# Two-layer trunk step: the hand-over between the layers is reordered (early conversion of two weight units, tile 0's residual, normalisation in two parts)

## The chip, the cores and the metric

One core of a Trainium2 chip runs the whole program in one launch. The metric is device time in microseconds. The kernel before took 1678.09 us (median of 3 runs, 1678.04 to 1678.79).

## The reference, cut to what matters

Two groups of tokens go through two layers with shared weights: 256 latent tokens (two tiles of 128 rows) and 128 context tokens (one tile). The model width D is 1024.

```python
def trunk_layer(x, cond, lp_norm, lp_mix, lp_moe, ctx, lam_init):
    mod = jax.nn.silu(cond) @ w_mod_l + b_mod_l
    sh1, sc1, g1, sh2, sc2, g2 = jnp.split(mod[..., None, :], 6, axis=-1)
    h = rmsnorm(x, norm_mix_l) * (1.0 + sc1) + sh1
    y, new = mixer_sublayer(h, lp_mix, ctx, lam_init)     # h @ w_in first, then four mixers
    x = x + g1 * y
    h = rmsnorm(x, norm_ffn_l) * (1.0 + sc2) + sh2
    x = x + g2 * hier_moe(h, *lp_moe)                     # top-1 group, top-2 experts in it
    return x, new
```

After the second layer a last rmsnorm gives the outputs. All data is float32. `cond` differs between the two groups, so the latent tiles 0 and 1 have one set of shifts and scales and the context tile 2 another.

## The kernel before, in words

**Weights.** All weights come from HBM as units of 128 x 1024 floats (512 KB). SyncE (SP) issues their loads in order into the six slots of `raw`; a slot is loaded again once its last user has signalled. For a precise float32 product each unit is converted: ScalarE (ACT) writes a rounded high part `whi`, VectorE (DVE) or GpSimd (POOL) the rest `wlo = raw - whi`, into one of three places, and TensorE (PE) makes three products (L1391 to L1393). Activations are split in the same way, into `hhi` and `hlo`.

**Order.** `schedule()` writes one list of steps; each engine's program walks it and takes what is its own. So each engine runs its instructions strictly in the order in which its branch of the code was written, and waits on semaphores in that order.

**The end of a layer.** The experts run over seven row tiles of 24 units each; in the last one, DVE finishes with unit 23's `wlo`. SP's loads of the next layer's first six units (positions p = 0 to 5) wait, each for the `wlo` of one of the units 18 to 23. Position 0 is product unit 0, positions 1 to 4 are modulation blocks, position 5 is product unit 1. The last tile's result in the banks S goes through ACT to `yo` in two copies (L1326, L1327); PE sends its rows back to their tokens with a selection matrix (`back_to_tokens`, L1866) and adds the rows that earlier tiles left in `y_sorted`, which POOL gathered into `yacc`. DVE multiplies by the gate `gbc` and adds to `x`, tile by tile (the step `end`); each tile signals `layer_end`. PE fills its time with products that nobody reads (`keep_busy`).

**The begin of a layer** (the step `("norm", 0)`). ACT squares and sums each tile, POOL makes 1/root (`rstd`, L861 and L865; behind them in its order stands a `yo_free`, L966, that waits for the last product of the layer before), DVE or ACT scales the tile into `xn`, PE turns `xn` into columns (`columns`, L1411), DVE applies gain and shift (`probT`, L2045), ACT and DVE split into `hhi` and `hlo`, and product unit 0 begins on PE. ACT converts unit 0 here (L1005), DVE makes its `wlo`.

**x is saved.** The slot for the first projection, `Aq`, is the same memory as part of `x`. So SP writes `x` to `x_scratch` (L747) and ACT's first copy of `Aq` (L1134) waits for it. In SP's order this stands behind four loads for later modulation blocks (`late_home`, L733), two tables (L735, L736) and the loads that follow units 0 and 1 and the modulation blocks.

```python
if arg == "Aq" and t == 0:
    act.wait_ge(*x_saved.at(l, 0))
```

Of the kernel before, what the change touches and what calls it, by code (L numbers as in the profile page):

```python
# [102 lines left out]
BUSY_BEGIN, BUSY_END, BUSY_GEMM = 6, 20, 10  # L103
# [9 lines left out]
def schedule():  # L113
# [4 lines left out]
    def put(g, *steps):  # L118
        after[g] += steps
# [7 lines left out]
    put(0, ("dma", "stateC"))  # L127
    put(4, ("mgate",))
# [106 lines left out]
def tiles_of(s):  # L235

    cuts = [0] + [r[2] for r in SCHEDULE if r[0] == "rest" and r[1] == s[1]] + [TILES]
    n = cuts.index(s[2]) if s[0] == "rest" else 0
    return range(cuts[n], cuts[n + 1])

# [50 lines left out]
def program(nc, a, out, counts):  # L291
# [4 lines left out]
    with ctx:  # L296
# [201 lines left out]
        layer_end = sg("layer_end", credit=TILES)  # L498
        dve_ord, act_ord, pool_ord = sg("dve_ord"), sg("act_ord"), sg("pool_ord")
# [192 lines left out]
        def _(sp):  # L692
# [11 lines left out]
            for l in range(layers):  # L704
# [26 lines left out]
                sp.wait_ge(*layer_end.at(l, -1))  # L731
                for i in range(MQ):
# [5 lines left out]
                for s in SCHEDULE:  # L738
# [5 lines left out]
                    elif s == ("dma", "saveX"):  # L744
                        sp.wait_ge(tokens_in, 16 * TILES)
                        sp.wait_ge(*layer_end.at(l, -1))
# [231 lines left out]
        def _(act):  # L978
# [8 lines left out]
            for l in range(layers):  # L987
# [9 lines left out]

                def split(g):
# [41 lines left out]
                for s in SCHEDULE:  # L1040
                    if s[0] == "norm":
                        w = s[1]
                        if w:
                            need(*unit_done(NG - CONV + 1))
                            high(0, 1)
                        for t in range(TILES):
                            if w == 1:
# [15 lines left out]
                        split(0)  # L1063
# [6 lines left out]
                        act.wait_ge(*rstd_pool.at(l, 1))  # L1070
                        xn_act.of(nc.scalar.activation(xn[:, 1, :], x[:, 1, :], ACT.Copy, scale=st[:, 1:2]))
                        for c in range(KD):
                            act.wait_ge(*hf_dve.at(l, c))
                            hh_act.of(nc.scalar.activation(hhi[:, c, :], chunk(c), ACT.Copy))
                            if c == 3:
                                split(1)
                                late_rows(0)
# [216 lines left out]
                    elif s == ("experts",):  # L1294
                        def one_tile(i, last, first=False):
# [46 lines left out]
        def _(pe):  # L1342
# [26 lines left out]
            for l in range(layers):  # L1369
# [36 lines left out]
                def columns(c):  # L1406

                    b = FOUR[c % 4]
                    free(b)
                    for t in range(TILES):  # L1410
                        mm = nc.tensor.transpose((T if b[0] == "T" else S)[:, int(b[1]), t * P:(t + 1) * P],  # L1411
                                                 xn[:, t, c * P:(c + 1) * P], ident[:, :])
                    nt_pe.of(mm)
                    read[b] = (hf_dve, c)

                def late_turned(q):

                    columns(4 + 2 * q)
                    columns(5 + 2 * q)
# [1120 lines left out]
```

## Time and profile before

| what | us |
|---|---|
| median of 3 runs | 1678.09 |
| the profiled execution's own time | 1681.39 |
| its span, first to last instruction | 1679.8 |
| busy: PE / DVE / ACT / POOL | 1651.4 / 996.9 / 862.5 / 642.7 |

The span is one execution seen by the hardware profiler, which makes it some microseconds longer than the runs without it. Busy is the time in which an engine ran instructions of its own; for PE this includes the products that nobody reads.

### The profile page before, as it was taken

To read this page: it belongs to the slowest core of one execution; us is meant where nothing else is said; L and a number is where in the kernel's file an instruction comes from. 1 tells how busy PE (TensorE), PEld (TensorE's weight loads), DVE (VectorE), ACT (ScalarE), POOL (GpSimd) and SP (SyncE) were. 2 spreads that over 40 slices of the span, in tenths; PEclk is the share of its full clock that TensorE was granted. 3 is DMA by queue.
4 is the path that set the end of the run, shared out by engine and by line. 5 is a ranking of instruction groups with operands and counts; after the bars stand their busy time and mean duration, and the time that the engine had idled before them with its cause. 6 is when DMAs were issued, how large, how long until landed. Compare 5 with 4: busy or idle time off the path is not lost.

```text
span 1679.8 us, 26741 instructions
## 1 busy us (share of the span) xinstructions
PE 1651.4 (98%) x9997; PEld 1337.1 (80%) x9997; DVE 996.9 (59%) x1662; ACT 862.5 (51%) x1455; POOL 642.7 (38%) x408
## 2 busy tenths in 40 slices
PE   8999999999999999999999999999999999999998
PEld 7788887777888887777778888777778888877776
DVE  3137567564451179999860384765634503999997
ACT  2443344544443347888644343554445333588884
POOL 0644454335467711000125455543345766100002
PEclk9999999999999999999999999999999999999999
DMA  9723343353556569999865233333354564799994
GB/s 353 268 89 110 107 151 128 105 181 140 191 206 244 210 217 398 391 375 379 309 228 188 101 117 121 130 120 144 138 182 162 199 242 160 267 407 376 383 368 161
DMA packets 128112, 367.23 MB, mean 219 GB/s; under 512 B 12028, under 2 KB 42364, under 8 KB 128000
## 3 DMA queue, kind: packets, MB, share of 16 engines
q1 hardware_dynamic: 93872, 319.80, 51.7%
q10 hardware_dynamic: 27504, 21.74, 4.1%
q0 software_dynamic: 6624, 24.18, 3.8%
q8 instruction: 72, 1.18, 0.3%
q14 instruction: 40, 0.33, 0.1%
HBM read 341.71 MB, written 23.97 MB: 218 GB/s over the span
## 4 chain that ended last, share of the span: by engine, by line
PE 84%; DVE 8%; ACT 2%; issue 2%; DMA 2%; POOL 1%; SPq 1%; POOLq 0%; DVEq 0%; ACTq 0%
PE G L1391 20%; PE G L1393 19%; PE G L1392 19%; PE S L1391 3%; PE S L1393 3%; PE S L1392 3%; DVE wlo L1930 2%; DVE pA L1930 2%; PE T L1717 2%; PE O L1467 2%; PE O L1748 2%; PE S L1703 2%; DMA x_scratch<-pA 2%; DVE prob L1930 1%; PE T L1621 1%
## 5 line engine op out<-in xcount | busy, mean ns | idle before, releaser
L856 POOL TENSOR_TENSOR wlo<-raw,whi 128x1024 fp32r<-128x1024 f32 x198 | 489.0, 2475 | 558.1 <-ACT whi L1005 557.9
L1391 PE MATMUL G<-whi,hhi 128*128 128x512 f32 (+1 forms) x1440 | 578.4, 402 | 10.3 <-DVE wlo L1930 5.5
L1393 PE MATMUL G<-whi,hlo 128*128 128x512 f32 (+1 forms) x1440 | 558.3, 388 | 0.0
L1392 PE MATMUL G<-wlo,hhi 128*128 128x512 f32 (+1 forms) x1440 | 557.8, 387 | 0.0
L1391 PEld LDWEIGHTS G<-whi,hhi 128*128 128x128 f32 x1440 | 271.0, 188 | 85.6 <-issue 16.4
L1393 PEld LDWEIGHTS G<-whi,hlo 128*128 128x128 f32 x1440 | 270.8, 188 | 57.5
L1392 PEld LDWEIGHTS G<-wlo,hhi 128*128 128x128 f32 x1440 | 271.6, 189 | 46.8
L1005 ACT ACTIVATE whi<-raw 128x1024 fp32r<-128x1024 f32 x204 | 214.8, 1055 | 98.6 <-PE G L1393 66.5
L1930 DVE TENSOR_TENSOR wlo<-raw,whi 128x1024 fp32r<-128x1024 f32 x150 | 181.7, 1225 | 13.3 <-ACT whi L1013 9.2
L1013 ACT ACTIVATE whi<-raw 128x1024 fp32r<-128x1024 f32 x144 | 152.5, 1060 | 28.6 <-PE G L1393 16.5
L1930 DVE TENSOR_TENSOR wlo<-pA,whi 128x1024 fp32r<-128x1024 f32 x72 | 88.0, 1225 | 29.3 <-ACT whi L1013 24.5
L1013 ACT ACTIVATE whi<-pA 128x1024 fp32r<-128x1024 f32 x72 | 76.5, 1063 | 29.2 <-PE S L1393 15.2
L1930 DVE TENSOR_TENSOR wlo<-pB,whi 128x1024 fp32r<-128x1024 f32 x72 | 85.8, 1224 | 8.3 <-ACT whi L1013 7.8
L1232 ACT ACTIVATE prob<-prob,am 128x384 f32<-128x384 f32 x64 | 38.9, 609 | 99.5 <-DVE am L1930 53.2
L1013 ACT ACTIVATE whi<-pB 128x1024 fp32r<-128x1024 f32 x72 | 75.1, 1057 | 9.8 <-PE G L1393 8.8
L1391 PE MATMUL S<-whi,ehi 128*128 128x512 f32 x192 | 79.4, 413 | 0.1
L1391 PE MATMUL G<-whi,bhi 128*128 128x512 f32 x192 | 78.4, 408 | 0.0
L1393 PE MATMUL S<-whi,elo 128*128 128x512 f32 x192 | 75.2, 392 | 0.0
L1393 PE MATMUL G<-whi,blo 128*128 128x512 f32 x192 | 75.1, 391 | 0.0
L1392 PE MATMUL S<-wlo,ehi 128*128 128x512 f32 x192 | 75.1, 391 | 0.0
L1392 PE MATMUL G<-wlo,bhi 128*128 128x512 f32 x192 | 74.9, 390 | 0.0
L851 POOL TENSOR_TENSOR sink_col<-ones 128x1 f32<-128x1 f32 x26 | 15.0, 577 | 154.1 <-ACT yo L1329 77.2
(405 smaller groups left out, 2292.1 us busy)
## 6 DMA issues: line engine op xcount, KB each, us to landing
raw<-in_units SPq DMA_DIRECT2D x423, 512.0 KB, 5.1
pA<-in_units SPq DMA_DIRECT2D x78, 512.0 KB, 5.9
pB<-in_units SPq DMA_DIRECT2D x72, 512.0 KB, 6.1
h_sorted<-sig POOLq DMA_DIRECT2D x12, 514.0 KB, 6.4
hs<-h_sorted POOLq DMA_DIRECT2D x10, 514.0 KB, 7.3
y_sorted<-yo POOLq DMA_DIRECT2D x10, 512.0 KB, 6.9
bias<-in_nat_bias ACTq DMA_DIRECT2D x16, 256.0 KB, 3.4
pB<-rows_scratch ACTq DMA_DIRECT2D x8, 512.0 KB, 9.1
```

What stands on the lines that cost most here:

```text
L856: lo_done.of(nc.gpsimd.tensor_tensor(wlo[:, k, :], raw[:, POS_OF[g] % RAW, :], whi[:, k, :].bitcast(F32), ALU.subtract))
L1005: hi_done.of(nc.scalar.activation(whi[:, g % CONV, :], raw[:, p % RAW, :], ACT.Copy))
L1013: hi_done.of(nc.scalar.activation(whi[:, n % CONV, :], expert_raw(n), ACT.Copy))
L1232: e = nc.scalar.activation(prob[:, u % 2, m, lo:lo + w], src, ACT.Exp, bias=am[:, u % 2, i:i + 1], accum_out=am[:, u % 2, 4 + i:5 + i])
L1391: nc.tensor.matmul(dst, st_hi, mv_hi, start=start, stop=False)
L1392: nc.tensor.matmul(dst, st_hi, mv_lo, start=False, stop=False)
L1393: return nc.tensor.matmul(dst, st_lo, mv_hi, start=False, stop=stop)
L1467: mm = nc.tensor.matmul(O[32 * q:32 * q + 32, c0:c0 + P], cond[:, k, :], raw[:, MODPOS[j - MQ + 1 + q] % RAW, k * P:(k + 1) * P], start=(k ...
L1703: nc.tensor.matmul(S[:, m, 0:256], q, kT[r, kj, 0:256], start=True, stop=True)
L1717: mm = nc.tensor.transpose(T[:, m, b * P:(b + 1) * P], prob[:, u % 2, m, b * P:(b + 1) * P], ident[:, :])
L1748: mm = nc.tensor.matmul(O[64 * m:64 * m + 64, to], values(b, lo, 64), pr, **fl)
L1930: return V.tensor_tensor(o, i0, i1, op)
```

## The change

- In the last row tile of a layer that has a successor, ACT converts the next layer's product units 0 and 1 (`next_split`) ahead of the two `yo` copies. DVE makes unit 0's `wlo` and the first shift and gain columns (`first_gains`) at the start of the step `end`.
- In `end`, tile 0 takes `yacc * gbc` into `x` ahead of the wait for PE's product, which is then added on its own.
- In the norm step of both layers, ACT scales the tiles 0 and 1, PE turns the first four column blocks of these two alone, and the context tile is scaled by DVE and turned inside product unit 0, ahead of that unit's tile 1 (step `("ctx",)`), through the bank O.
- In the second layer `x` is saved right behind `layer_end`, ahead of the late loads.
- `keep_busy` at a layer's end: 20 products become 2; ahead of unit 0: 10 become 5.

```diff
-BUSY_BEGIN, BUSY_END, BUSY_GEMM = 6, 20, 10
+BUSY_BEGIN, BUSY_END, BUSY_GEMM = 6, 2, 5
+    put_inside(0, 1, ("ctx",))
...
+NORM4 = ("S0", "S1", "T1", "T0")
+LOW_ORDER = [(0, 0), (0, 1), (1, 0), (1, 1), (0, 2), (0, 3), (1, 2), (1, 3)]
+PART = (slice(0, 2 * P), slice(2 * P, 3 * P))
...
                 sp.wait_ge(*layer_end.at(l, -1))
+                if l > 0:
+                    x_saved.of(sp.dma_start(a["x_scratch"].rearrange("t p n -> p t n"), x))
                 for i in range(MQ):
                     lq_in.of(sp.dma_start(late_home[i], a["units"][bass.ds(l * NU + (RINGN + NEXT + i), 1), :, :]
...
-                    elif s == ("dma", "saveX"):
+                    elif s == ("dma", "saveX") and l == 0:
...
+                def next_split(g):
+                    p = POS_OF[g]
+                    w = w_in[p % RAW]
+                    act.wait_ge(w.handle, w.value(l + 1, p // RAW))
+                    act.wait_ge(*e_unit.in_tile(l, NT - 1, UT, UT - CONV + g))
+                    hi_done.of(nc.scalar.activation(whi[:, g % CONV, :], raw[:, p % RAW, :], ACT.Copy))
...
                         for t in range(TILES):
+                            if w == 0 and t == 2:
+                                scaled(0)
+                                scaled(1)
...
+                            if last and l + 1 < layers:
+                                next_split(0)
+                                next_split(1)
                             act.wait_ge(*e_unit.in_tile(l, i, UT, UT - 1))
                             act.wait_ge(*yo_free.in_tile(l, i, 1, -1))
                             if last:
...
+                def context_columns():
+                    free("O")
+                    for c in range(FULL):
+                        mm = nc.tensor.transpose(O[:, c * P:(c + 1) * P], xn[:, 2, c * P:(c + 1) * P], ident[:, :])
+                    nt_pe.of(mm)
+                    read["O"] = (hf_dve, column_part(1, FULL - 1))
...
                         keep_busy(S[:, 0, 0:P], BUSY_BEGIN)
-                        need(xn_dve, 1)
-                        need(xn_act, 0)
-                        for c in range(4):
-                            columns(c)
+                        need(xn_act, 1)
+                        for c in range(FULL):
+                            if NORM4[c] == "T0":
+                                pe.wait_ge(*layer_end.at(l, -1))
+                            columns(c, range(2))
                         keep_busy(G[:, 2, 0:P], BUSY_GEMM)
+                    elif s == ("ctx",):
+                        need(xn_dve, 0)
+                        context_columns()
...
-                                if c == 0 and t == 0:
-                                    need(hl_dve, kk)
+                                if c == 0 and t in (0, 2):
+                                    need(hl_dve, low_part(t // 2, kk))
...
                     elif s == ("end",):
+                        if l + 1 < layers:
+                            dve.wait_ge(*hi_done.at(l + 1, 0))
+                            lo_done.of(tt(wlo[:, 0, :], raw[:, POS_OF[0] % RAW, :], whi[:, 0, :].bitcast(F32), ALU.subtract))
+                            first_gains(l + 1)
                         dve.wait_ge(*g_in.at(l, 3))
                         dve.wait_ge(*m_out.at(l, 5))
+                        dve.wait_ge(*y_in[0].at(l, 0))
+                        own(tt(yacc[:, 0, :], yacc[:, 0, :], gbc[:, 0, :], ALU.mult))
+                        own(tt(x[:, 0, :], x[:, 0, :], yacc[:, 0, :], ALU.add))
                         for t in range(TILES):
...
-                            if t:
-                                own(*(tt(yacc[:, t, h], last_bank(t, hf), gbc[:, t // 2, h], ALU.mult)
-                                      for hf, h in enumerate(halves)))
-                            else:
-                                own(*(tt(yacc[:, t, h], yacc[:, t, h], last_bank(t, hf), ALU.add)
-                                      for hf, h in enumerate(halves)))
-                                own(tt(yacc[:, t, :], yacc[:, t, :], gbc[:, t // 2, :], ALU.mult))
+                            own(*(tt(yacc[:, t, h], last_bank(t, hf), gbc[:, t // 2, h], ALU.mult)
+                                  for hf, h in enumerate((slice(0, 512), slice(512, D)))))
                             layer_end.of(tt(x[:, t, :], x[:, t, :], yacc[:, t, :], ALU.add))
```

ACT, between the last expert unit of the first layer (`whi` of unit 23, its load counted by `w_in5`) and the columns of the second, before:

```order
L1013 ACTIVATE whi<-raw 128x1024 [waits e_unit,w_in5]
L1326 ACTIVATE yo<-S 128x512 [waits yo_free,e_unit]
L1327 ACTIVATE yo<-S 128x512
L1056 ACTIVATE prob,st<-pA 128x1024 [waits layer_end]
L1056 ACTIVATE probT,st<-pA 128x1024 [waits layer_end]
L1056 ACTIVATE sig,st<-pA 128x1024 [waits layer_end]
L1005 ACTIVATE whi<-raw 128x1024 [waits w_in0]
L1071 ACTIVATE pB<-pA,st 128x1024 [waits rstd_pool]
```

The same place now (L1047 is the conversion of an expert unit, L1030 is `next_split`, `pB` holds `xn`, `pA` holds `x`):

```order
L1047 ACTIVATE whi<-raw 128x1024 [waits e_unit,w_in5]
L1030 ACTIVATE whi<-raw 128x1024 [waits e_unit,w_in0]
L1030 ACTIVATE whi<-raw 128x1024 [waits e_unit,w_in5]
L1374 ACTIVATE yo<-S 128x512 [waits yo_free,e_unit]
L1375 ACTIVATE yo<-S 128x512
L1098 ACTIVATE prob,st<-pA 128x1024 [waits layer_end]
L1098 ACTIVATE probT,st<-pA 128x1024 [waits layer_end]
L1083 ACTIVATE pB<-pA,st 128x1024 [waits rstd_pool] x2
L1098 ACTIVATE sig,st<-pA 128x1024 [waits layer_end]
```

Two conversions now stand ahead of the `yo` copies, and the second of them has a wait for the load counted by `w_in5`, the next layer's position 5.

SP, behind the six loads of the next layer, before:

```order
L721 DMA raw<-in_units 128x1024 [waits e_lo] x6
L733 DMA pA<-in_units 128x1024 [waits layer_end]
L733 DMA pA<-in_units 128x1024 x2
L733 DMA pC<-in_units 128x1024
L735 DMA prow<-in_prow 128x930
L736 DMA small<-in_small 128x288
L721 DMA raw<-in_units 128x1024 [waits lo_done]
L721 DMA raw<-in_units 128x1024 [waits mod_pe] x4
L749 DMA cT<-in_state_C 128x8x128
L747 DMA x_scratch<-pA 128x3x1024 [waits layer_end,tokens_in]
```

And now:

```order
L746 DMA raw<-in_units 128x1024 [waits e_lo] x6
L758 DMA x_scratch<-pA 128x3x1024 [waits layer_end]
L760 DMA pA<-in_units 128x1024 x3
L760 DMA pC<-in_units 128x1024
L762 DMA prow<-in_prow 128x930
L763 DMA small<-in_small 128x288
L746 DMA raw<-in_units 128x1024 [waits lo_done]
L746 DMA raw<-in_units 128x1024 [waits mod_pe] x4
L775 DMA cT<-in_state_C 128x8x128
```

The write of `x` moved past seven loads and two tables, to the first place behind `layer_end`.

## Rows read from the trace of the kernel before

**Rows 1.** The page, part 1: busy us of each engine.

```profile
PE 1651.4 (98%) x9997; PEld 1337.1 (80%) x9997; DVE 996.9 (59%) x1662; ACT 862.5 (51%) x1455; POOL 642.7 (38%) x408
```

**Rows 2.** The chain of waits, 834 to 884: start, us, what held it.

```profile
836.18 1.83 PE G L1866 x4
838.13 1.30 DVE pA L1930 x2
...
845.63 1.24 DVE pA L1930
...
850.17 0.53 PE T L1411 x3
850.80 1.64 DVE probT L2045 x4
...
852.91 1.15 DVE wlo L1930
854.10 0.50 PE G L1391
...
864.23 13.81 DMA x_scratch<-pA
```

**Rows 3.** Timeline of PE: start, us, instruction, idle before it and its releaser.

```profile
835.16 1.02 PE L1871 MATMUL G<-pA,ident 128*128 128x512 f32 x2
...
842.98 1.02 PE L1866 MATMUL O<-yo,prob 128*128 128x512 f32 x2
843.84 5.97 PE L1448 MATMUL S<-ident 128*128 128x128 f32 x52
...
865.29 0.31 PE L1479 MATMUL O<-pA,cond 128*32 128x128 f32 x3
...
878.86 0.77 PE L1391 MATMUL G<-whi,hhi 128*128 128x512 f32 x1 [2.53 <-ACT pA L1134]
```

**Rows 4.** Timeline of ACT between the layers.

```profile
831.22 1.06 ACT L1013 ACTIVATE whi<-raw 128x1024 fp32r<-128x1024 f32 x1 [0.31 <-PE S L1393]
835.36 0.60 ACT L1326 ACTIVATE yo<-S 128x512 f32<-128x512 f32 x1 [3.08 <-PE S L1393]
...
848.90 1.13 ACT L1071 ACTIVATE pB<-pA,st 128x1024 f32<-128x1024 f32 x1
```

**Rows 5.** Timeline of SP's queue, 833 to 834.2.

```profile
833.57 0.33 SPq L721 DMA_DIRECT2D raw<-in_units  x1
```

**Rows 6.** DMA issues, 833 to 834.2: count, KB, us from issue to landing.

```profile
raw<-in_units SPq DMA_DIRECT2D x1, 512.0 KB, 5.4
```

**Rows 7.** Timeline of POOL between the layers.

```profile
844.09 0.36 POOL L966 TENSOR_TENSOR sink_col<-ones 128x1 f32<-128x1 f32 x1 [19.70 <-PE O L1866]
...
844.67 0.58 POOL L865 TENSOR_TENSOR st<-st,cval 128x1 f32<-128x1 f32 x1
...
846.99 0.95 POOL L865 TENSOR_TENSOR st<-st,cval 128x1 f32<-128x1 f32 x1
```

**Rows 8.** Timeline of DVE: the rest of a column block's split.

```profile
852.36 0.55 DVE L1930 TENSOR_TENSOR hlo<-probT,hhi 128x384 fp32r<-128x384 f32 x1
```

**Rows 9.** Stretches: us, busy of PE, PEld, DVE, ACT, POOL, PEclk, DMA share, GB/s.

```profile
50.00:51.50 1.50, 0.95 (x5) 0.45 (x3) 0.00 (x0) 0.10 (x1) 1.04 (x1) 1.00 0.99 404
51.50:53.00 1.50, 0.85 (x4) 0.75 (x5) 0.00 (x0) 1.50 (x3) 0.00 (x0) 1.00 0.83 259
...
878.59:882.00 3.41, 3.14 (x8) 2.49 (x9) 0.00 (x0) 3.00 (x5) 2.26 (x1) 0.50 0.18 71
```

**Rows 10.** Timeline of PE in the first layer.

```profile
52.15 0.47 PE L1391 MATMUL G<-whi,hhi 128*128 128x512 f32 x1 [1.19 <-ACT pA L1134]
```

**Rows 11.** DMA issues, 820 to 850.

```profile
small<-in_small SPq DMA_DIRECT2D x1, 144.0 KB, 7.5
```

**Rows 12.** Timeline of PE and DVE at the end of the program.

```profile
1667.91 1.02 PE L1866 MATMUL O<-yo,prob 128*128 128x512 f32 x2
...
1670.57 1.23 DVE L1930 TENSOR_TENSOR pA<-pA 128x1024 f32<-128x1024 f32 x1
```

More of the change, by code:

```diff
@@ L1068, in late_rows @@
                             mod_act.of(nc.scalar.activation(mrow[:, q * P:(q + 1) * P], O[:, 2 * q * P:(2 * q + 1) * P], ACT.Copy))
[L1070 to L1073, printed above, removed]
+                        for cn, part in enumerate(PART):
+                            for c in range(FULL):
+                                act.wait_ge(*hf_dve.at(l, column_part(cn, c)))
+                                hh_act.of(nc.scalar.activation(hhi[:, c, part], chunk(c)[:, part], ACT.Copy))
+                        if l == 0:
+                            split(1)
+                        late_rows(0)
+                        for c in range(FULL, KD):
+                            act.wait_ge(*hf_dve.at(l, column_part(1, c)))
                             hh_act.of(nc.scalar.activation(hhi[:, c, :], chunk(c), ACT.Copy))
-                            if c == 3:
-                                split(1)
-                                late_rows(0)
                             if c == 5:
@@ L2035, in _ @@
-                        gains(1, PC_NMIX, 0, NEXT // 2)
-                        for c in range(KD):
-                            dve.wait_ge(*nt_pe.at(l, c))
-                            if c > 3:
-                                need(hl_dve, c - 4)
+                        if l == 0:
+                            first_gains(l)
+                        for q in range(2):
+                            for cn in range(2):
+                                if (q, cn) == (0, 1):
+                                    if l == 0:
+                                        first_low(0)
+                                    dve.wait_ge(*rstd_pool.at(l, 2))
+                                    xn_dve.of(V.tensor_scalar(xn[:, 2, :], x[:, 2, :], st[:, 2:3], None, ALU.mult))
+                                    for c in (2, 3):
+                                        hf_dve.of(scaled(c, 0))
+                                if q == 0:
+                                    for c in (0, 1):
+                                        hf_dve.of(scaled(c, cn))
+                                elif cn == 0:
+                                    for c in (2, 3):
+                                        hf_dve.of(scaled(c, 1))
+                                for c in (2 * q, 2 * q + 1):
+                                    low(c, cn, PART[cn])
@@ L2048, in _ @@
-                            hf_dve.of(ins)
-                            if c == 1:
-                                low(0)
-                                first_low(0)
-                                low(1)
-                            elif c == 3:
-                                low(2)
-                                low(3)
-                                first_low(1)
-                            elif c > 3 and c % 2:
+                            scaled(c, 0)
+                            hf_dve.of(scaled(c, 1))
@@ L2058, in _ @@
+                            if c % 2:
                                 low(c - 1)
```

72 lines of the change are left out of this document (45 added, 27 removed).

## The prediction

> **What bounds the kernel now.** I read the page's busy times first, then the chain of waits over the hand-over between the layers, then each engine's timeline there, and last the DMA issues. PE is busy for 98% of the span [rows 1], but that counts products nobody reads, 52 records of them for 5.97 us between the layers [rows 3], so the share says nothing on the hand-over. The chain does: from 836.18 to 854.10 it leaves PE's useful work and runs through DVE's four-fold update, the square and root, `xn`, the column work and unit 0's `wlo` [rows 2]. These 18 us are what the change is about. Then the chain stays with PE until the write of `x` (issued at 864.23, 13.81 us to landing), for which PE stands still 2.53 us ahead of 878.86 [rows 2, 3]. Other places that the change touches: the first layer's begin, where PE waits 1.19 us for the same write [rows 10], and the program's end.
>
> I work on the profiled execution: 1681.39 us of its own, a span of 1679.8. The runs shown have a median of 1678.09, 3.30 less, so I carry my difference over to 1678.09 as it is.
>
> **Part 1: the two early conversions.** ACT runs in its written order, and the order now puts unit 1's conversion ahead of the `yo` copies. It waits for position 5's load. That load was issued at 833.57 [rows 5] and takes 5.4 us [rows 6], so it lands at 839.0; nothing in the change moves it, because it waits for unit 23's `wlo`, and that still stands ahead of the new instructions on DVE. Conversion 1.06 us [rows 4]: the first `yo` copy starts at 839.0 + 1.06 = 840.1 instead of 835.36 [rows 4], 4.7 us late. Unit 0's conversion costs nothing, because it runs in ACT's 3.08 us of idle time ahead of 835.36 [rows 4]; unit 1's had been in nobody's way where it stood.
>
> Behind the `yo` copy everything hangs by fixed distances: PE's last product of the layer ends at 842.98 + 1.02 = 844.0 [rows 3], so it would end at 848.7. But PE now has nothing to do from 836.2 (its first product, 835.16 + 1.02, needs no `yo`) [rows 3] until 840.7, 4.5 us. After the idle 2.53 us ahead of 878.86 the granted clock stood at 0.50, that is 1.2 GHz, from 878.59 to 882.00 [rows 3, 9]; in the 1.19 us of the first layer it stayed at 1.00 [rows 9, 10]. 3.14 us of busy time at half clock [rows 9] are 1.57 us lost. I take one such stretch: last product at 850.3. From both sides: no loss, 848.7; two stretches, 851.9.
>
> The Trainium skill says the same of such waits (TensorE: Matmul & The Clock Gate, section "HAM oscillation — how this bites in real kernels"): a wait for a DMA lets the clock fall, and the next tile starts cold. The trace agrees, as the row of 0.50 shows. For the load, the skill's fit of 2.0 us plus bytes over 436 GB/s (DMA: Bandwidth & Descriptors, section "Anatomy of one DMA — SWDGE (gpsimd) path") would give an estimate of 3.2 us for 512 KB instead of the 5.4 of the trace, and by it the `yo` copies would be 2.5 us late, not 4.7, and my sum 2.2 us lower; the measured time is of this very load, so it decides.
>
> **Part 2: tile 0 ahead of its sums.** For tile 0, DVE had two sums, a product and an addition, 838.13 to 841.94 (1.30 + 1.24 + 1.24, with handings); now two half products and the addition, 1.30 + 1.24 = 2.55. The early product and addition lie in DVE's idle time ahead of the products. This takes 1.25 us off a chain bound by DVE. But tile 2 needs PE's last product, and that ends at 844.0 before, with DVE's own turn at tile 2 only 0.3 us later (its last addition starts at 845.63, behind a 1.30 pair) [rows 2]. So the gain at tile 2 is 0.2 to 0.3 us, the rest is waiting for PE. At the hand-over tile 2 now ends at 850.3 + 0.13 + 2.55 = 853.0.
>
> **Part 3: norm in two parts.** POOL's roots stand behind the `yo_free` that waits for the last product [rows 7], so tile 0's root does not get earlier than that: from 844.0 to the end of its root is 844.67 + 0.58 - 844.0 = 1.25, so 851.5. Tile 1's root then falls under DVE's addition for tile 2 (851.7 to 853.0). Beside such DVE work the same instruction took 0.95 instead of 0.58 [rows 7]; free of it, the root would end at 852.3, held until the addition is over and 0.4 more at 853.4. I take 853.3, by the held row. ACT's scaling 1.13 [rows 4] to 854.4, PE's first turn at 854.6, two turns instead of three: 0.63 - 0.11 = 0.52 (850.17 to 850.80 were 0.63 for three) [rows 2], so DVE begins at 855.1.
>
> From there to product unit 0 took 854.10 - 850.80 = 3.30 before, with unit 0's `wlo` in it [rows 2]. Now it is a block of 256 columns (estimate 0.54, a third of the 1.64 for four [rows 2]), its high part on ACT (estimate 0.45) and its low part (estimate 0.42, from 0.55 for 384 columns [rows 8]), with handings 1.5. Unit 0 starts at 856.6, 2.5 us later than before. Bounds: 854.0 (no cold clock, root free), and 858.2 (two cold stretches).
>
> Turning the context tile inside unit 0 is work that stood ahead of it: four turns, 0.5 us, now on PE's path. Its inputs come in time: the third root ends near 857, DVE's scaling and the turn fall beside unit 0's 12 products on the latent tiles. Fewer idle products (8 instead of 26) leave PE idle from about 852.1 to 854.6, 2.5 us, as long as the wait that cost a cold stretch [rows 3]; it may or may not, so half of 1.57: 0.8.
>
> **Part 4: x saved early.** Written right behind tile 2 at 853.0, it has about 22 us until ACT's first copy of `Aq`. So the 2.53 us go, and the cold 1.57 behind them: 4.1 gained. What is late next is the `wlo` of the fourth unit from POOL, by about 0.2. Cost: the late loads stand behind 1.57 MB more. Their last took 7.5 us from issue [rows 11]; at the 404 GB/s of a full queue [rows 9] the write adds 3.9, so the tables land near 853 + 3 + 7.5 + 3.9 - 2 = 865. PE's first use of a late load was at 865.29 [rows 3] and is now at 865.3 + 2.5 + 0.5 + 0.8 = 869.1. Hidden, with some 4 us to spare.
>
> **Part 5: both ends.** In the first layer unit 0 starts some 0.4 us earlier, but PE then waits for the write of `x`, which comes from a queue at 404 GB/s and a DMA share of 0.99 [rows 9], full since the start. Nothing gained, 0.3 at best. At the program's end tile 2 waits for a product that ends at 1667.91 + 1.02 = 1668.93 and would be done at 1668.93 + 0.13 + 2.55 = 1671.6, instead of 1670.57 + 1.23 = 1671.8 [rows 12]: 0.2 gained.
>
> **The sum.** +2.5 (unit 0 starts later) + 0.5 (context turns) + 0.8 (second cold stretch) - 4.1 + 0.2 (the write's wait, less what follows it) - 0.2 (end) = -0.3, and with half of the first layer's chance -0.4. That is 1681.39 - 0.4 = 1681.0 profiled, 1677.7 as a median. The two big terms cancel: what the earlier write gives, the late `yo` copies take.
>
> **The rivals.**
>
> *The load does not hold ACT.* If position 5 were there in time, `yo` would start at 835.4, tile 2 end at 846.7, tile 1's root at 847.1, DVE's columns begin at 848.9 and unit 0 at 850.4, 3.7 earlier. Sum: -3.7 + 0.5 - 3.9 - 0.2 = -7.3, so 1670.8. For it: ACT's idle 3.08 us look like room for both conversions. Against it: room of 3.08 us ends at 835.36, and the load lands at 839.0.
>
> *The late loads become the bound.* If the write of `x` takes its 13.81 us again [rows 2] and the late loads land 7.5 behind it, they land at 853.0 + 13.8 + 7.5 = 874.3; PE waits 5.2 us at 869.1 and falls cold once more, 1.57. Sum: -0.4 + 6.8 = +6.4, so 1684.5. It decides from a landing later than 869.1, 16 us behind tile 2. Against it: the 13.81 had six loads queued ahead of the write, and now it is first.
>
> *The cold clock costs less.* Without the first stretch and with a free root unit 0 starts at 854.0: -2.6 and -0.8 against my sum, 1674.3. That is the lower edge of the likeliest case, and two stretches and a second full one, +1.6 + 0.8, 1680.1, its upper one.
>
> **How the numbers follow.** The likeliest case, 1677.7 with 1674.3 to 1680.1 around it: 0.74. The load not holding ACT: 0.10. The late loads as the bound: 0.11. Others, 0.05, spread over both sides. A range of 1673.5 to 1681.2 holds the likeliest case and leaves out most of the two rivals. This kernel's measurement can tell 0.2%, 3.4 us, from no change. Faster by more: 0.10 and a part of the likeliest case's lower edge, 0.17. Slower by more: 0.12. Within: 0.71.
>
> **What would show it.** In the changed kernel's trace: ACT's second early conversion should wait for a DMA until about 839, and the first `yo` copy start near 840; PE should stand idle some 4.5 us behind its first product at the end of the first layer, with a granted clock of 0.50 near it; unit 0 should start 2 to 3 us later than 854.10; the wait of PE for the write of `x` should be gone from the second layer and still be there in the first. I am wrong if `yo` starts at 835 or if PE waits for a late load.

## The result, and the profile after

The changed kernel takes 1683.48 us, the median of 9 runs (1681.28 to 1685.87), against 1678.09 of the kernel before beside it (9 runs, 1676.72 to 1680.26). The ratio is 1.003, 95% interval 1.0022 to 1.0038: slower by 0.3%, where I had said no change, and outside my range. The profiled execution of the changed kernel took 1681.74 us with a span of 1679.8, the same span as that of before; six of its eight other runs are longer than the profiled one, and all nine runs of the kernel before are shorter than the 1681.39 of its own profiled execution. That is the first hint at the error.

The busy time of PE, part 1 of the page, against [rows 1]:

```profile
PE 1641.2 (98%) x9905; PEld 1324.9 (79%) x9905; DVE 1000.4 (60%) x1670; ACT 866.7 (52%) x1465; POOL 640.8 (38%) x408
```

It is 10 us shorter in the same span, and 92 instructions fewer: the kernel lost products that nobody reads, not work, so here too the share says nothing.

The hand-over between the layers came out as forecast. The timeline of ACT (start, us, instruction, idle time before it and its releaser), against [rows 4]:

```profile
832.63 1.07 ACT L1030 ACTIVATE whi<-raw 128x1024 fp32r<-128x1024 f32 x1 [0.32 <-PE S L1441]
839.55 1.06 ACT L1030 ACTIVATE whi<-raw 128x1024 fp32r<-128x1024 f32 x1 [5.85 <-DMA raw<-in_units]
840.51 0.58 ACT L1374 ACTIVATE yo<-S 128x512 f32<-128x512 f32 x1
```

Unit 1's conversion holds ACT for 5.85 us until its load is there, and the first `yo` copy starts at 840.51 (forecast 840.1) instead of 835.36. The timeline of PE, against [rows 3]:

```profile
835.20 1.02 PE L1930 MATMUL G<-pA,ident 128*128 128x512 f32 x2
841.14 3.68 PE L1925 MATMUL G<-yo,prob 128*128 128x512 f32 x4 [4.92 <-ACT yo L1374]
...
849.81 1.02 PE L1925 MATMUL O<-yo,prob 128*128 128x512 f32 x2
850.67 1.95 PE L1503 MATMUL S<-ident 128*128 128x128 f32 x16
854.18 0.66 PE L1459 MATMUL S<-ident,pB 128*128 128x128 f32 x4 [1.56 <-ACT pB L1083]
...
856.26 0.47 PE L1439 MATMUL G<-whi,hhi 128*128 128x512 f32 x1
```

PE stands idle 4.92 us (forecast 4.5), its last product ends at 850.83 (850.3), unit 0 starts at 856.26 (856.6). Three stretches there (us, busy of PE, PEld, DVE, ACT, POOL, granted clock, DMA share, GB/s), against [rows 9]:

```profile
836.00:840.00 4.00, 0.22 (x1) 0.00 (x0) 1.93 (x2) 0.45 (x1) 0.00 (x0) 1.00 0.39 152
841.30:844.60 3.30, 3.30 (x4) 1.27 (x5) 0.00 (x0) 0.28 (x1) 0.00 (x0) 0.50 0.00 0
...
853.00:856.00 3.00, 1.82 (x16) 1.82 (x17) 1.80 (x4) 2.90 (x6) 0.68 (x2) 1.00 0.54 217
```

Behind the long wait the clock stands at 1.2 GHz for 3.41 us (841.27 to 844.68); behind the short one of 1.56 us at 852.6 it does not fall. POOL's roots, against [rows 7]:

```profile
850.92 0.19 POOL L992 TENSOR_TENSOR sink_col<-ones 128x1 f32<-128x1 f32 x1 [26.51 <-PE O L1925]
...
852.14 0.55 POOL L891 TENSOR_TENSOR st<-st,cval 128x1 f32<-128x1 f32 x1
```

The second row is tile 1's root. It took 0.55 beside DVE's addition (852.26 to 853.49), so the 0.95 that I had taken was too long. What I had not seen is in SP's queue and in ACT some 15 us later. SP's timeline, then ACT's:

```profile
853.51 0.38 SPq L758 DMA_DIRECT2D x_scratch<-pA  x1
...
859.05 5.77 SPq L746 DMA_DIRECT2D raw<-in_units  x5
```

```profile
869.33 1.06 ACT L1039 ACTIVATE whi<-raw 128x1024 fp32r<-128x1024 f32 x1 [2.49 <-DMA raw<-in_units]
```

The first of these five loads is unit 2's. It stands behind the write of `x`, takes 10.3 us from issue to landing (the view of DMA issues), and ACT waits 2.49 us for it. The chain of waits, against [rows 2], runs through this load to the fourth product unit, the one that [rows 3] has at 878.86:

```profile
852.26 1.24 DVE pA L1989
853.51 0.38 SPq L758
...
859.05 10.26 DMA raw<-in_units
869.33 1.07 ACT whi L1039
...
871.96 2.28 DVE acol L1989
...
879.20 2.39 POOL wlo L882
881.64 0.50 PE G L1439
```

Unit 0 is not on this chain: it goes from DVE's last addition straight into SP's queue, where the write, the late loads and the tables take 5.54 us to issue ahead of unit 2's load (853.51 to 859.05). PE's waits on the way to the fourth unit are 0.76, 0.44 and 0.76 us. One link comes with the lateness: DVE's `acol` took 2.28 us while POOL's `wlo` ran (871.82 to 874.22). In after_swap (below), where the two do not meet, it took 0.16.

PE's wait for the write itself is gone from the second layer and stays in the first (1.33 us ahead of 53.00).

### The profile page after: what moved, and what is told of

The parts are those of the page before. It is cut to its first block, busy times and chain, and to the rows that moved or that the text cites. A ratio compares the mean times of both kernels' runs of the same rounds, so it can differ in the third digit from the quotient of the medians.

```text
span 1679.8 us, 26577 instructions
## 1 busy us (share of the span) xinstructions
PE 1641.2 (98%) x9905; PEld 1324.9 (79%) x9905; DVE 1000.4 (60%) x1670; ACT 866.7 (52%) x1465; POOL 640.8 (38%) x408
## 4 chain that ended last, share of the span: by engine, by line
PE 83%; DVE 8%; ACT 3%; DMA 3%; issue 2%; POOL 1%; SPq 1%; POOLq 0%; ACTq 0%; DVEq 0%
PE G L1439 20%; PE G L1441 19%; PE G L1440 19%; PE S L1439 3%; PE S L1441 3%; PE S L1440 3%; DVE wlo L1989 2%; PE T L1776 2%; PE O L1522 2%; PE O L1807 2%; DVE pA L1989 2%; PE S L1762 2%; DVE prob L1989 1%; ACT whi L1047 1%; DMA raw<-in_units 1%
## 5 line engine op out<-in xcount | busy, mean ns | idle before, releaser
L1047 ACT ACTIVATE whi<-raw 128x1024 fp32r<-128x1024 f32 x144 | 152.4, 1060 | 28.5 <-PE G L1441 16.3
L1047 ACT ACTIVATE whi<-pA 128x1024 fp32r<-128x1024 f32 x72 | 76.5, 1063 | 29.3 <-PE S L1441 15.3
L1047 ACT ACTIVATE whi<-pB 128x1024 fp32r<-128x1024 f32 x72 | 75.1, 1056 | 10.1 <-PE G L1441 9.1
```

The lines of the kernel that those rows point to most:

```text
L1047: hi_done.of(nc.scalar.activation(whi[:, n % CONV, :], expert_raw(n), ACT.Copy))
```

## The experiments

Twelve runs were made, ten of edited kernels and two of the unchanged ones, in three groups, each beside the kernel before on the same chip (medians there 1678.47, 1678.52 and 1677.84). The ratios are the record's and not the quotients of the two medians (for before_save that would be 0.9991). The record names no chip for the changed kernel's 1683.48, so differences from it "by the medians" may go across chips. Theory A: the late `yo` copies carry the slowdown, as my sum had them, and the gains that were to pay for them are smaller than I had said. Rivals: B, the idle products that were taken out; D, the other parts of the change; C and Q came up on the way, with S and N as their opposites. The expectations use the letter C for two things: in yo_first, after_busy and before_save for loads that come late behind the early write, from e0_before on for a first profile that was not a usual execution.

| kernel | us, median (runs) | ratio to before, 95% interval |
|---|---|---|
| yo_first | 1675.81 (11) | 0.9987, 0.9978 to 0.9996 |
| after_busy | 1683.24 (7) | 1.0026, 1.0015 to 1.0037 |
| before_save | 1676.96 (11) | 0.9997, 0.9987 to 1.0006 |
| before_tile0 | 1676.51 (11) | 0.9990, 0.9981 to 0.9999 |
| e0_before | 1678.65 (8) | 1.0002, 0.9992 to 1.0012 |
| before_two_early | 1684.83 (6) | 1.0038, 1.0025 to 1.0050 |
| after_warm | 1679.99 (11) | 1.0009, 1.0000 to 1.0018 |
| after_save_late | 1682.69 (12) | 1.0029, 1.0019 to 1.0040 |
| after_swap | 1679.84 (11) | 1.0007, 0.9998 to 1.0016 |
| yo_swap | 1673.10 (12) | 0.9973, 0.9963 to 0.9983 |
| yo_swap_both | 1671.70 (5) | 0.9958, 0.9944 to 0.9972 |
| e1_after | 1683.32 (5) | 1.0024, 1.0009 to 1.0038 |

**yo_first**: the changed kernel with unit 1's conversion behind the two `yo` copies.

```diff
                             if last and l + 1 < layers:
                                 next_split(0)
-                                next_split(1)
...
                                 yo_act.of(nc.scalar.activation(yo[:, 512:D], S[:, 1, :], ACT.Copy))
+                                if l + 1 < layers:
+                                    next_split(1)
```

Expected: 

> The changed kernel with unit 1's early conversion behind the two yo copies instead of ahead of them (unit 0's stays ahead). Theory A (the late yo copies are the loss: ACT waits until about 839 for position 5's load, PE stands idle 4.9 us and goes on at half clock): the first yo copy starts near 835.4 again, PE's idle 4.92 us and the cold stretch behind it are gone, product unit 0 starts near 850.5, and the time is 5 to 8 us under the changed kernel's 1683.5, that is 1675.5 to 1678.5, ratio to before 0.9985 to 1.0003. Theory B (fewer idle products let the clock fall in more places, whatever ACT does): 0 to 2 us under the changed kernel, ratio 1.002 to 1.003, granted clock still below that of the kernel before. Theory C (the write of x ahead of the late loads makes later loads late): yo and unit 0 as in A, but ACT's wait of 2.5 us for unit 2's load stays or grows, since the loads leave at a time set by the end of tile 2; 2 to 4 us under the changed kernel.

ACT's timeline of this kernel:

```profile
836.03 0.60 ACT L1373 ACTIVATE yo<-S 128x512 f32<-128x512 f32 x1 [1.72 <-PE S L1442]
...
840.39 1.06 ACT L1030 ACTIVATE whi<-raw 128x1024 fp32r<-128x1024 f32 x1 [3.27 <-DMA raw<-in_units]
```

The conversion still waits for its load, but nobody waits for ACT then. PE's gap is gone, unit 0 starts at 850.10, and the kernel is 7.7 us quicker than the changed one by the medians, where theory A expected 5 to 8 and C 2 to 4. Theory A holds. The wait that C named is there all the same: ACT waits 2.47 us for unit 2's load, and from unit 0 to the fourth unit it is 25.37 us, as in the changed kernel (25.38).

**before_two_early**: the other direction, the early conversions put into the kernel before.

```diff
...
-                        split(0)
+                        if l == 0:
+                            split(0)
...
-                                split(1)
+                                if l == 0:
+                                    split(1)
...
+                            if last and l + 1 < layers:
+                                next_split(0)
+                                next_split(1)
```

Expected: 

> The kernel before with the two conversions alone moved ahead of the yo copies at the end of a layer; nothing else of the change. Theory A (the late yo copies carry the slowdown): yo 4.7 us late, PE idle near 4.5 us, half clock behind it; last product 6.3 us later and tile 2 with it, less what later waits absorb: 4 to 7 us slower than before, ratio 1.0024 to 1.0042. Theory D (the other parts carry it: context turns, fewer idle products, norm in two parts): at most 2 us, ratio 1.0012.

It is 6.3 us slower than the kernel before, with `[4.85 <-ACT yo L1339]` in PE's row at 841.17. That is as much as the whole change costs, and D, which expected 2 us at most, falls. The clock stays low twice as long here as in the first profile of the changed kernel:

```profile
840.32:843.73 3.41, 2.56 (x3) 1.18 (x4) 0.00 (x0) 1.29 (x3) 0.00 (x0) 0.50 0.00 0
843.73:847.10 3.37, 3.37 (x5) 1.35 (x4) 1.97 (x3) 0.00 (x0) 0.00 (x0) 0.50 0.00 0
```

**after_busy**: `BUSY_END` and `BUSY_GEMM` back at 20 and 10.

```diff
-BUSY_BEGIN, BUSY_END, BUSY_GEMM = 6, 2, 5
+BUSY_BEGIN, BUSY_END, BUSY_GEMM = 6, 20, 10
```

Expected: 

> The changed kernel with the idle products of before (20 at a layer's end, 10 ahead of unit 0, instead of 2 and 5), nothing else. Theory A: within 1 us of the changed kernel (ratio to before 1.002 to 1.004), as PE's long wait for yo stands ahead of these products. Theory B: the loss is the clock that falls in the gaps that the 2 and 5 leave, also in the first layer's begin: 3 to 5 us under the changed kernel, ratio 1.000 to 1.001, granted clock of all runs at 0.995 or above. Theory C: as A.

1683.24 against 1683.48: no gain, where B expected 3 to 5 us, although six of its seven runs have a mean clock of 0.995 or 0.996. B falls; before_two_early, which keeps the 20 and the 10, is as slow as the changed kernel too. But the equal time hides two differences. In the trace the products at the layer's end hold PE until 860.06, so that unit 0 starts 8.67 us behind the last product (854.42 to 863.09) instead of 5.43. From there to the fourth unit it is 22.90 us instead of 25.38, because unit 0 starts so late that nobody waits for unit 2's load any more. The idle products cost 3.2 us and hide 2.5.

**after_warm**: products that nobody reads while PE waits for `yo`, so that only the clock's share goes.

```diff
                         nc.tensor.matmul(last_bank(1, 0), ident[:, :], yacc[:, 1, 0:512], start=True, stop=False)
+                        if l + 1 < layers:
+                            keep_busy(G[:, 1, 0:P], 22)
```

Expected: 

> The changed kernel with 22 products that nobody reads ahead of PE's wait for yo, so that PE is busy while the copies are late. Theory A with the clock's share as predicted: yo still late by 4.7 us, but no half clock at 841; last product 1.6 us earlier, and 1.2 to 2.4 us faster than the changed kernel, ratio to before about 1.0015 to 1.0023. If the clock's share is nothing: as the changed kernel, 1.003. If the products themselves hold the path: slower than 1.003.

PE's timeline, and the stretch behind the `yo` copies:

```profile
835.26 5.07 PE L1503 MATMUL G<-ident 128*128 128x128 f32 x44
840.61 1.55 PE L1925 MATMUL G<-yo,prob 128*128 128x512 f32 x3 [0.28 <-ACT yo L1374]
```

```profile
840.60:844.00 3.40, 3.39 (x8) 1.63 (x9) 1.29 (x2) 0.44 (x1) 0.00 (x0) 1.00 0.00 0
```

`yo` is as late as in the changed kernel, but the clock stays at 1.00. From PE's first product with `yo` to its last one it is 7.99 us, as in the kernel before (7.98), against 9.69 in the changed kernel's first profile and 10.72 in e1_after, its second. So the low clock costs 1.7 us where one stretch of 3.41 us follows the wait, near the 1.57 that I gave it, and 2.7 where 6.83 us follow. Of the six profiles with this wait three show 3.41 us (the changed kernel's first, after_busy, after_save_late) and three 6.83 (e1_after, before_two_early, after_swap). By the medians filling the wait is worth 3.5 us, more than either row.

**before_save**: the early write of `x` alone, in the kernel before.

```diff
                 sp.wait_ge(*layer_end.at(l, -1))
+                if l > 0:
+                    x_saved.of(sp.dma_start(a["x_scratch"].rearrange("t p n -> p t n"), x))
...
-                    elif s == ("dma", "saveX"):
+                    elif s == ("dma", "saveX") and l == 0:
                         sp.wait_ge(tokens_in, 16 * TILES)
-                        sp.wait_ge(*layer_end.at(l, -1))
```

Expected: 

> The kernel before with the write of x moved alone: in the second layer right behind layer_end, ahead of the late loads. Theory A: the wait of 2.53 us for it and the 1.5 us of half clock behind it go, PE waits nowhere new for more than 0.5 us: 3 to 4 us under before, ratio 0.9976 to 0.9984. Theory C: the late loads, the loads of unit 2 and of the slots behind it come 4 us later, PE stands at unit 1's or unit 2's end instead: between 1 us under and 2 us over before, ratio 0.9995 to 1.001. Theory B says nothing of it.

The ratio of 0.9997 can't be told from no change, and its interval (2.2 us under to 1.0 over) leaves out the 3.9 us of my sum (0.9977); by the medians it is 1.5 us quicker. The ratio lies in theory C's range, but in its trace nobody waits for a late load: unit 2's is issued at 854.28, behind unit 0's `wlo`, as in the kernel before. From unit 0 to the fourth unit it is 22.40 us, 22.90 in e0_before: half a microsecond is what this row gives. This is where the sum broke, and two runs say why.

**e0_before**: the kernel before, unchanged, profiled once more.

Expected: 

> The kernel before, unchanged, for a second profile of it. Theory C (the execution I sized my term from was not the usual one): no half clock near 878 or 1431, a mean clock of 0.997 against the 0.995 of the first profile, PE's wait for the write of x under 1.2 us, 1676.5 to 1679 us. Theory S (the stall and the cold stretch belong to the kernel before): idle 2.5 us near 876, 0.50 for 3.4 us behind it, about 1681 us.

Its mean clock, PE's row that answers to 878.86 in [rows 3], ACT's row ahead of it, and the stretch of [rows 9]:

```profile
core 0: 1676.6 us, clock 0.997
```

```profile
878.12 0.47 PE L1391 MATMUL G<-whi,hhi 128*128 128x512 f32 x1 [0.64 <-ACT pA L1134]
```

```profile
877.38 0.60 ACT L1134 ACTIVATE pA<-G 128x512 f32<-128x512 f32 x1 [2.28 <-DMA x_scratch<-pA]
```

```profile
878.59:882.00 3.41, 3.41 (x16) 2.70 (x16) 0.00 (x0) 2.25 (x4) 3.00 (x2) 1.00 0.45 153
```

PE waits 0.64 us, not 2.53, and the clock stays at 1.00. The write landed 22.1 us behind unit 0's start (865.54 + 11.8 - 855.22) and 23.9 in the execution that I had worked on (864.23 + 13.81 - 854.10, [rows 2]). Theory C holds: of 84 runs of the kernel before on these chips 8 had a mean clock of 0.995 or less, as the first profile had, and took 1680.2 to 1682.4; 53 had 0.997 or more and took 1675.0 to 1679.8.

**after_save_late**: the changed kernel with the write back at its old place.

```diff
-                if l > 0:
-                    x_saved.of(sp.dma_start(a["x_scratch"].rearrange("t p n -> p t n"), x))
...
-                    elif s == ("dma", "saveX") and l == 0:
+                    elif s == ("dma", "saveX"):
                         sp.wait_ge(tokens_in, 16 * TILES)
+                        sp.wait_ge(*layer_end.at(l, -1))
```

Expected: 

> The changed kernel with the write of x back at its old place in the queue. By my prediction's term the write's wait and the cold stretch behind it come back, 3 to 4 us slower than the changed kernel, ratio 1.005 to 1.0055. Theory C (in the usual execution that term is small): 0 to 1.5 us, ratio 1.003 to 1.004.

No slower than the changed kernel, 0.8 us quicker by the medians, where my term asked for 3 to 4 us more and theory C for 0 to 1.5. But not because nothing happens: PE's and ACT's timelines and the clock behind the wait are

```profile
880.83 0.47 PE L1438 MATMUL G<-whi,hhi 128*128 128x512 f32 x1 [1.82 <-ACT pA L1178]
```

```profile
866.75 1.04 ACT L1038 ACTIVATE whi<-raw 128x1024 fp32r<-128x1024 f32 x1
```

```profile
882.03:885.44 3.41, 3.41 (x9) 2.60 (x8) 0.00 (x0) 1.52 (x3) 3.41 (x2) 0.50 0.22 42
```

PE waits 1.82 us for the write and falls to half clock, and unit 2's conversion at 866.75 waits for no load any more. From unit 0 to the fourth unit it is 24.56 us (856.27 to 880.83), with half of the 3.41 us at half clock lost behind it, against 25.38 with the early write. So with the faster hand-over both places of the write cost about the same: late, PE waits for it; early, unit 2's load waits behind it. That gave theory Q.

**after_swap**: the write in between, behind the five loads of the stream and ahead of `state_C`'s, whose load takes the write's old place.

```diff
-                if l > 0:
-                    x_saved.of(sp.dma_start(a["x_scratch"].rearrange("t p n -> p t n"), x))
...
-                    elif s == ("dma", "saveX") and l == 0:
-                        sp.wait_ge(tokens_in, 16 * TILES)
+                    elif s == ("dma", ("stateC", "saveX")[l == 0]):
+                        if l == 0:
+                            sp.wait_ge(tokens_in, 16 * TILES)
                         x_saved.of(sp.dma_start(a["x_scratch"].rearrange("t p n -> p t n"), x))
-                    elif s == ("dma", "stateC"):
+                    elif s == ("dma", ("saveX", "stateC")[l == 0]):
```

Expected: 

> The changed kernel, with the second layer's write of x moved behind the first five loads of the stream, ahead of the one of state_C (which takes the write's old place). Theory Q (the early write puts 1.57 MB ahead of unit 2's load, and ACT waits for it): the 2.49 us of ACT's wait for that load go, the stretch from unit 0 to the fourth unit falls from 25.4 to about 22.9 us, 2 to 2.5 us faster than the changed kernel, ratio to before about 1.0015. Theory N (that wait is hidden, or the context turns hold the stretch): the stretch stays at 25 us, 1.003.

SP's queue and ACT's conversion of unit 2:

```profile
857.28 8.85 SPq L746 DMA_DIRECT2D raw<-in_units  x5
866.18 0.43 SPq L772 DMA_DIRECT2D x_scratch<-pA  x1
```

```profile
867.46 1.04 ACT L1038 ACTIVATE whi<-raw 128x1024 fp32r<-128x1024 f32 x1
```

The load takes 7.3 us instead of 10.3 and nobody waits for it; from unit 0 to the fourth unit it is 22.94 us (856.95 to 879.89) instead of 25.38 (856.26 to 881.64). It is 3.5 us quicker than the changed kernel beside it (e1_after, 1683.32), in spite of the late `yo`; 2 to 2.5 were expected, and the rows give 2.4. Q holds. The Trainium skill (DMA: Bandwidth & Descriptors, section "Queues, rings and completion order") states that descriptors of one ring are consumed in ring order; the two landing times of this load, 10.3 us behind the write and 7.3 ahead of it, agree.

**yo_swap** and **yo_swap_both**: unit 1's conversion behind `yo`, and the write moved as above in the second layer, then in both. The diff is that of yo_swap_both against yo_first:

```diff
-                if l > 0:
-                    x_saved.of(sp.dma_start(a["x_scratch"].rearrange("t p n -> p t n"), x))
...
-                    elif s == ("dma", "saveX") and l == 0:
-                        sp.wait_ge(tokens_in, 16 * TILES)
+                    elif s == ("dma", "stateC"):
+                        if l == 0:
+                            sp.wait_ge(tokens_in, 16 * TILES)
                         x_saved.of(sp.dma_start(a["x_scratch"].rearrange("t p n -> p t n"), x))
-                    elif s == ("dma", "stateC"):
+                    elif s == ("dma", "saveX"):
```

Expected of yo_swap: 

> Unit 1's conversion behind the yo copies, and the write of x moved as in the run above. Theory Q: 2 to 2.5 us faster than with the yo copies first alone, 1673.3 to 1674, ratio 0.9972 to 0.9976. Theory N: 1675.8, 0.9987. If the write then lands late again: idle near 870 and 1677 or more.

Expected of yo_swap_both: 

> As the run above, and the write of x ahead of state_C in the first layer too. Theory Q: the write lands 2.6 us earlier, at about 50, the first layer's idle time of 1.2 to 1.9 us near 51.6 falls under 0.5; 1 to 1.5 us faster than the run above, 1672 to 1673. If the load behind the write is then late: no gain.

ACT's timeline of yo_swap, then PE's of yo_swap_both in the first layer, against [rows 10]:

```profile
859.13 1.04 ACT L1038 ACTIVATE whi<-raw 128x1024 fp32r<-128x1024 f32 x1
...
869.22 0.60 ACT L1178 ACTIVATE pA<-G 128x512 f32<-128x512 f32 x1 [0.21 <-DMA x_scratch<-pA]
```

```profile
52.25 0.50 PE L1439 MATMUL G<-whi,hhi 128*128 128x512 f32 x1 [0.16 <-POOL wlo L881]
```

In the first, both waits of ACT are gone but 0.21 us; in the second, PE's wait in the first layer (1.08 us in yo_swap) is gone as well. 0.9973 and 0.9958: both beat the two kernels, yo_swap by what theory Q expected (0.9972 to 0.9976), and the second is the quickest of all that ran. The step between the two, 1.4 us by the medians, lies within their intervals.

**before_tile0**: tile 0's rows joined ahead of its sums, alone in the kernel before.

```diff
+                        dve.wait_ge(*y_in[0].at(l, 0))
+                        own(tt(yacc[:, 0, :], yacc[:, 0, :], gbc[:, 0, :], ALU.mult))
+                        own(tt(x[:, 0, :], x[:, 0, :], yacc[:, 0, :], ALU.add))
...
```

Expected: 

> The kernel before with tile 0's rows joined ahead of its sums alone. All theories: 0.2 us at each of the two layer ends, since tile 2 waits for PE's last product, so 0 to 0.6 us under before, ratio 0.9996 to 1.000, which runs of this spread hardly show; in the trace tile 0's end is 1.25 us earlier and tile 2's 0.2. If POOL's roots were held up by DVE's additions, tile 1's root would come earlier too and up to 1 us would be won.

0.9990, that is 1.7 us (2.0 by the medians), where I had allowed 0.6 at most; the interval begins at 0.2. In its trace unit 0 starts 9.90 us behind the layer's last product, 10.08 in e0_before, so 0.2 at the hand-over as forecast; from the program's last product to its end it is 10.09 us, 10.80 in e0_before, so 0.7 there. The rest has no row; both kernels' runs spread over more than that.

**e1_after**: the changed kernel, unchanged, profiled once more.

Expected: 

> The changed kernel unchanged, for a second profile. Theory C (the first profile of it was one of its quicker executions, as the first of before was one of its slower): a mean clock of 0.992 to 0.994 with one or two half-clock stretches more than the first, 1683 to 1685 us. If the clock is 0.995 again: 1681.5, and the difference stays without a row.

Its mean clock is 0.992, its span 1684.6, and the low stretches are longer and one more:

```profile
839.84:843.25 3.41, 2.11 (x3) 1.08 (x4) 0.00 (x0) 1.73 (x3) 0.00 (x0) 0.50 0.00 0
843.25:846.67 3.42, 3.42 (x5) 1.35 (x5) 1.61 (x3) 0.00 (x0) 0.00 (x0) 0.50 0.00 0
1433.76:1437.17 3.41, 3.41 (x17) 3.41 (x17) 2.31 (x11) 0.00 (x0) 0.56 (x1) 0.50 0.07 20
1437.17:1440.59 3.42, 3.42 (x18) 3.42 (x17) 2.11 (x11) 0.00 (x0) 0.00 (x0) 0.50 0.51 134
```

The first pair, 6.83 us, follows the late `yo`. The second pair is not the change's: a stretch near 1423 to 1434 was there in 4 of 14 profiles, that of before among them, and its cause stays open. Of 14 runs of the changed kernel 8 had a clock of 0.992 or 0.993 (1682.9 to 1686.6), 6 had 0.995 (1680.9 to 1683.3).

## Why the prediction was wrong

The starts and ends below are from PE's timeline, the last column is the span:

| profile | `yo` product | last product ends | unit 0 | fourth unit | program's last product ends | end |
|---|---|---|---|---|---|---|
| before, the one I used | 836.02 | 844.00 | 854.10 | 878.86 | 1668.93 | 1679.8 |
| e0_before | 837.16 | 845.14 | 855.22 | 878.12 | 1665.80 | 1676.6 |
| changed, first | 841.14 | 850.83 | 856.26 | 881.64 | 1669.67 | 1679.8 |
| e1_after | 841.14 | 851.86 | 857.29 | 882.76 | 1674.54 | 1684.6 |
| yo_first | 836.68 | 844.67 | 850.10 | 875.47 | 1663.60 | 1673.7 |
| yo_swap | 835.22 | 843.20 | 848.63 | 871.53 | 1660.52 | 1670.6 |

Every sign that I had named came true: ACT waits for its load, `yo` starts near 840, PE's gap and the half clock are there, unit 0 starts 2.2 us later than 854.10, and PE waits neither for the write in the second layer nor for a late load. None of these signs looked at the loads of the stream.

*Part 1, the early conversions: right.* The `yo` copies came 0.4 us later than forecast, PE's gap was 4.92 for 4.5. One cold stretch (half clock) was forecast; it came with 3.41 us in three profiles and with 6.83 in three others, so the "two stretches, 851.9" of my bounds (851.86 in e1_after) is as frequent a case. From PE's first product of the hand-over, the one ahead of `yo`, to its last it is 15.63 us in the first profile and 17.51 in e1_after, 8.84 in both profiles of the kernel before: 6.8 and 8.7 us, where the sum had 6.3. The Trainium skill's fit beside the load's time is, by the title of its section, for DMAs of the gpsimd path, and this load is SP's, so its 3.2 us say little here; the load took 5.9 us in the changed kernel.

*Parts 2 and 3, tile 0 and the norm: right in kind, 0.9 us too dear.* From the last product to unit 0 I had 6.3 us; it is 5.42 or 5.43 in every profile with the split norm (10.10 before) but after_busy's: the root was not held. The second cold stretch, 0.8 in the sum, did not come, the wait was 1.56 us and not 2.5. The context turns cost 0.5 as forecast: from unit 0's first product to the modulation block behind it 4.81 us (856.26 to 861.07), 4.30 before (854.10 to 858.40).

*Part 4, the failing step: "So the 2.53 us go, and the cold 1.57 behind them: 4.1 gained".* It failed twice.

First, the 4.1 belonged to one execution: in e0_before the wait is 0.64 and the clock stays up, and before_save gives nothing that can be told from zero. The hint was there: the profiled execution was 3.30 above the median. I had put such a difference down to the profiler, which no run shows: the changed kernel's profiled execution lies 1.7 us under the median of its runs, e0_before's 0.4 under. Beside e0_before it lost 1.9 us from unit 0 to the fourth unit and 2.4 from there to the program's last product (790.07 against 787.68), and had won 1.1 ahead of the hand-over. Yet I wrote "I carry my difference over to 1678.09 as it is". A term that the profile has and the median lacks can't be gained on the median.

Second, of the loads that the write was moved past I priced only the late ones. "Hidden, with some 4 us to spare" was right for them: the last landed at 865.0 and PE used it at 867.97. (The last table landed at 868.0 instead of 865; the 2 us that I took off there had no row.) But in SP's queue before, eleven loads and two tables stand between the layer's end and the write (846.89 to 862.81), not the seven loads that I counted. Unit 2's load, the next of them, I left out. With unit 0 starting 4.65 us closer to the end of the layer it is wanted sooner, and with 1.57 MB ahead it comes later: unit 0 to the fourth unit takes 25.38 us, 22.90 in e0_before, where 0.5 was the forecast. Neither the early write alone (before_save) nor the new hand-over alone (after_swap) makes anyone wait for this load; it takes both.

The rival "the late loads become the bound" had the mechanism and its time, 1684.5, was near, but for another load and at another price (2.5 us instead of 5.2). That its time lay near the measured one is luck.

*Part 5.* The first layer's wait stayed, as forecast. At the program's end 0.7 us are gained instead of 0.2: from the last product to the end it is 10.80 us in e0_before and 10.13 after, and before_tile0 has 10.09 by tile 0's part alone.

The sum from e0_before to the changed kernel's first profile: +5.69 (last product) - 4.65 (unit 0 closer to it) + 2.48 (to the fourth unit) + 0.35 (from there to the last product) - 0.67 (end) = +3.2, which is 1679.8 - 1676.6. The first term is less than the 6.8 of the late `yo` because this execution was 1.1 us ahead of e0_before's when PE's hand-over began (835.20 against 836.30). In e1_after the first term is 1.0 larger, and 3.75 more come behind the fourth unit (791.78 against 788.03 to the last product), where the stretch at 1433.76 is. The medians' +5.4 lies between these two. Some 0.4 of it stands outside the spans: a run's time is 1.5 to 1.7 us above its span in every run of the kernel before and its variants, 1.9 to 2.0 in the changed kernel's, and no row tells why.

The Trainium skill (TensorE: Matmul & The Clock Gate, section "HAM oscillation — how this bites in real kernels") describes a kernel in which PE's wait for a DMA lets the clock fall, so that the next tile of products starts cold. The traces agree: behind the wait of 4.92 us for `yo` the clock stood at 0.50, and in after_warm, where products fill the wait, at 1.00.

## What to carry to other kernels

Set the profiled execution beside the median first: where it is longer, count its half-clock stretches and one-time waits, and don't book as a gain what the median doesn't have. When a large transfer is moved forward in a queue, list every transfer that it passes with the moment at which each is wanted after the change, not before it. An early conversion on an engine that runs in order belongs behind the work that others wait for, unless its load is sure to be there.

## What the hardware showed that I had not expected

- The same wait of PE for `yo` was followed by 3.41 us at 1.2 GHz in one execution and by 6.83 in another (850.83 and 851.86 for the end of the last product); idle times of 1.56 us at the hand-over and of 1.33 in the first layer were followed by none, one of 1.82 us in after_save_late by 3.41.
- A stretch of 3.41 or 6.83 us at 1.2 GHz between 1423 and 1441 came in some executions of the same kernel and not in others, with PE busy through it (3.41 of 3.41 us). No run here tells why.
- The same DMA of 1536 KB took 6.4 us from issue to landing where it stood first in the queue, 10.9 to 13.8 behind loads; a load of 512 KB took 10.3 us behind it and 7.3 without it.
